# Hybrid decoder block on 8 cores: weight casts given a wait each, pooling sums and merge moved to VectorE, output groups and opening loads put in another order

## The chip, the cores and the metric

One Trainium2 chip, 8 cores, one launch. Every core runs the same program on its own data: four cores share one batch element, and each owns every fourth block of 128 rows. There is no communication between cores. The metric is device time in microseconds (us) of the slowest core.

## The reference

For x of shape (2, 8192, 1024), with all weights float32:

```
h = rmsnorm(x, norm1_g)
u, q, k, v, gl = split(h @ w_in)
ya = causal_multiscale_pool(u, pool_w, pool_scale) @ w_branch_a
yb = differential_attention(rmsnorm(q), rmsnorm(k), v, lam, subln_g) @ w_branch_b
g = sigmoid(gl + gate_b)
x = x + (g0 * ya + g1 * yb) @ w_out
x = x + square(relu(rmsnorm(x, norm2_g) @ w_ff1)) @ w_ff2
```

The pooling takes four groups of 128 channels, with trailing means over 2, 4, 8 and 16 positions, minus the token, then a 128x128 map per group. The attention has 4 heads; a query attends all earlier positions, with two softmaxes that are subtracted, and a linear bias by distance.

## The kernel before, in words

The kernel keeps one instruction list per engine and works out semaphores from declared reads and writes (`Prog.emit`); an instruction stands in its engine's queue where the Python code emits it, and every engine runs its queue in order. All of SBUF is one array, `arena`, and all instructions are recorded at one line (L173), so operations are told apart by shape and by time. A core works through these stages:

**Opening and projection** (0 to 437 us). For 16 groups g of 4 blocks (512 rows): load x (`xkv`), norm it (`norm_pieces`: ScalarE square and rsqrt, VectorE scaling, then eight TensorE transposes), and project to values, keys and, for the core's own block, queries (`proj_pieces`: four V pieces, four K pieces, one Q piece). The weights of V, K and Q are loaded as float32 (`load_wm`) and scaled to bf16 (`conv_wm`) in group 0, by VectorE for V and Q and by ScalarE for K. `sched_AB` puts the norms of the next group between pieces.

**Weight casts.** The feed-forward weights are cast to bf16 in DRAM by 32 DMAs on POOL's queue (`precasts`), 16 for `w_1` and 16 for `w_2`, which stand at steps 10, 24, 38, ... of the attention. Nine casts of other weights (`early`) wait for values of a projection group each. The 32 wait for nothing: `pc` is called with no reads.

**Attention** (437 to 1190 us). 640 steps over (s, h, tile): 256 steps for s=3, then 192, 128 and 64 (steps 0 to 639). A step is up to 4 score matmuls, one ScalarE exp over up to 128x1024, and up to 8 value matmuls; the scores run two steps ahead. Heads end with a chain on VectorE: `fin1` copies the sums out of PSUM, `fin1b`, `fin1c`, `fin1d` combine the two softmaxes, `fin1e` takes the inverse root (ScalarE Ln and Exp for the first four heads, a power on POOL for the rest), `fin2` scales and `fin3` transposes. They are hooked at 1, 2, 3, 4, 7 and 8 steps after the last step of the head.

Between steps, `pump` issues 1 to 4 matmuls of the other branches from a queue of groups: `grp_halo`, `grp_u` (the pooling input), `grp_pm` (the pooling map), `grp_gate`, `grp_br` and `grp_out`. All of them use PSUM bank 7 while the attention lasts, so a group waits until the one before it is evicted. `grp_u` copies its result to `uT` on VectorE, and POOL copies 16 halo columns and adds 1 to 4 times over shifted views of 128x4x144; `grp_pm` finishes the mean on VectorE and multiplies by the map. `grp_br` with br=1 has POOL add the two gated branches into `merged`. The queue is one list from s=3 to s=0.

**Drain** (1190 to 1375 us). What is left of the queue runs without attention: gates, branches and outputs of s=1 and s=0, the pooling input of s=0, and the norms of the feed-forward for the first block. Weights pass through a ring of three buffers: gate and branch weights `wch` (one load for each of 8 `fo`), `wob` (two), `wub`. SP's queue issues all these loads. `grp_out` also stores its result (`x1s<-arena`) and reloads the same buffer (`arena<-xkv`), and that reload waits on SP for the store. In `F4` the order is u0, out, map 0, u1, out, out, map 1, and so on.

**Feed-forward** (1375 to 1806 us), which the change leaves as it is.

## Time and profile before

| what | value |
|---|---|
| median of 3 runs | 1806.38 us (1805.61 to 1810.26) |
| the profiled execution | 1807.49 us |
| its span, on core 3, the slowest of eight (1788.8 to 1806.0) | 1806.0 us |
| PE busy | 1578.0 us (87%) |
| ACT busy | 972.3 us (54%) |
| DVE busy | 621.2 us (34%) |
| POOL busy | 132.7 us (7%) |
| DMA engines, mean | 103 GB/s |

The span runs from the first to the last instruction of the core; the profiled execution adds 1.5 us around it. PE is the TensorE matmul, ACT ScalarE, DVE VectorE, POOL GpSimd, SP the engine that issues most DMAs. A share over the whole span mixes stages with different limits, so the profile is read by stage, by the gaps of PE and by what ended them.

### The profile page before, as it was taken

The page shows a single profiled execution, that of the slowest core. Times are in us where ns is not written, and L with a number is a line of the kernel's source. Part 1 is how long each engine was busy: PE and PEld are TensorE (multiplying, and loading weights), DVE is VectorE, ACT ScalarE, POOL GpSimd, SP SyncE. Part 2 cuts the span into 40 slices and gives each one's busy share as a digit, 9 for nine tenths or more (in the row PEclk, how much of TensorE's full clock was granted, in tenths as well). Part 3 has the DMA queues.
Part 4 walks back from the last instruction along what each step waited for, and adds up shares of the span by engine and source line. Part 5 has one row for each costly group of instructions (what it writes and reads, how often), then busy time and mean ns, then how long its engine had stood idle before and what let it go on. Part 6 is the DMA issues. An engine that isn't in the chain of part 4 may idle for free.

```text
span 1806.0 us, 33393 instructions; the slowest of 8 cores (1788.8 to 1806.0 us)
## 1 busy us (share of the span) xinstructions
PE 1578.0 (87%) x12112; PEld 962.2 (53%) x12112; DVE 621.2 (34%) x1194; ACT 972.3 (54%) x1387; POOL 132.7 (7%) x165
## 2 busy tenths in 40 slices
PE   3798997089998998999888898787799999999999
PEld 1444443045877877777666665543344444444444
DVE  3565554053242113212333235553225134151231
ACT  3676665067999998988667786431113122040120
POOL 0000001000000011011120001212210000000000
PEclk9999999599999999999999999888999999999999
DMA  8345558931342121133443115337645120221102
GB/s 252 101 135 137 135 141 135 124 102 53 142 153 64 25 89 37 42 89 82 117 125 141 36 37 175 129 123 230 190 134 198 47 93 1 70 71 47 48 1 82
DMA packets 77472, 186.49 MB, mean 103 GB/s; under 512 B 38960, under 2 KB 39600, under 8 KB 73136
## 3 DMA queue, kind: packets, MB, share of 16 engines
q1 hardware_dynamic: 75040, 163.25, 28.4%
q0 software_dynamic: 2272, 21.11, 7.9%
q8 instruction: 100, 1.64, 0.4%
q14 instruction: 60, 0.49, 0.1%
HBM read 179.22 MB, written 47.32 MB: 125 GB/s over the span
## 4 chain that ended last, share of the span: by engine, by line
PE 60%; ACT 15%; DVE 8%; issue 6%; DMA 5%; another core or an unknown queue 3%; SPq 1%; DVEq 0%; ACTq 0%; POOL 0%; POOLq 0%
PE psum L173 60%; ACT arena L173 15%; DVE arena L173 8%; DMA x1s<-arena 2%; DMA arena<-xkv 1%; SPq L173 1%; DMA arena<-wch 1%; DVEq L163 0%; ACTq L163 0%; DMA arena<-wub 0%; DMA arena<-g2b 0%; POOL arena L173 0%; DMA arena<-corr 0%; ACT L173 0%
## 5 line engine op out<-in xcount | busy, mean ns | idle before, releaser
L173 PE MATMUL psum<-arena 128*128 128x129 bf16 (+3 forms) x12112 | 1578.0, 290 | 224.1 <-DVE arena L173 150.7
L173 PEld LDWEIGHTS psum<-arena 128*128 128x128 bf16 x12112 | 962.2, 99 | 839.4 <-issue 323.8
L173 ACT ACTIVATE arena<-psum,arena 128x1024 bf16<-128x1024 f32 (+4 forms) x704 | 634.0, 957 | 248.1 <-PE psum L173 205.6
L173 ACT ACTIVATE arena<-psum 128x512 bf16<-128x512 f32 (+1 forms) x288 | 168.8, 593 | 396.1 <-PE psum L173 354.8
L173 DVE SCALAR_TENSOR_TENSOR arena<-psum,arena 128x512 bf16<-128x512 f32 (+1 forms) x240 | 168.9, 710 | 274.8 <-ACT arena L173 199.2
L173 ACT ACTIVATE arena<-arena 128x1 f32<-128x1 f32 (+4 forms) x311 | 168.1, 549 | 123.3 <-DMA arena<-xkv 74.2
L173 DVE COPY arena<-psum 128x1024 bf16<-128x1024 bf16 (+5 forms) x166 | 99.8, 604 | 290.0 <-PE psum L173 233.2
L173 POOL TENSOR_TENSOR arena<-arena 128x512 bf16<-128x512 f32 (+7 forms) x104 | 108.2, 1042 | 808.2 <-DVE arena L173 802.6
L173 DVE SCALAR_TENSOR_TENSOR arena<-arena 128x128 f32<-128x128 f32 (+4 forms) x226 | 101.0, 448 | 43.8 <-POOL arena L173 24.9
L173 DVE TENSOR_SCALAR arena<-arena 128x1024 bf16<-128x1024 f32 (+4 forms) x193 | 92.9, 483 | 63.9 <-ACT arena L173 50.0
L173 DVE SCALAR_TENSOR_TENSOR arena<-arena,psum 128x512 f32<-128x512 f32 x64 | 43.7, 686 | 193.0 <-PE psum L173 187.0
L173 DVE TENSOR_TENSOR arena<-psum,arena 128x512 f32<-128x512 f32 x32 | 22.1, 692 | 196.0 <-PE psum L173 196.0
L173 DVE TENSOR_TENSOR arena<-arena 128x512 bf16<-128x512 f32 (+2 forms) x57 | 38.5, 682 | 61.3 <-ACT arena L173 42.7
L173 DVE CAST arena<-psum 128x512 bf16<-128x512 f32 x64 | 43.7, 682 | 8.6 <-PE psum L173 8.6
L173 POOL COPY arena<-arena 128x64 f32<-128x64 f32 x16 | 3.7, 234 | 386.5 <-DVE arena L173 386.5
L173 DVE TENSOR_SCALAR arena<-psum,arena 128x512 bf16<-128x512 f32 x16 | 12.0, 750 | 41.4 <-PE psum L173 41.4
L173 POOL DMA_DIRECT2D w_b<-w x32 | 16.5, 524 | 0.0
L173 ACT ACTIVATION_READ_ACCUMULATOR arena<-arena 128x1 f32 x82 | 15.4, 188 | 0.0
L173 DVE COPY arena<-arena 64x512 bf16<-64x512 bf16 x32 | 11.0, 343 | 1.6
L173 POOL DMA_DIRECT2D wpb<-pool_w x1 | 0.7, 728 | 115.6 <-DVE arena L173 115.6
L173 POOL DMA_DIRECT2D wch<-w_abc x4 | 2.2, 551 | 83.4 <-DVE arena L173 83.4
L173 POOL DMA_DIRECT2D wob<-w_oc x4 | 2.0, 489 | 83.5 <-DVE arena L173 83.5
(9 smaller groups left out, 15.3 us busy)
## 6 DMA issues: line engine op xcount, KB each, us to landing
arena<-xkv SPq DMA_DIRECT2D x64, 512.0 KB, 4.8
arena<-wch SPq DMA_DIRECT2D x32, 768.0 KB, 5.0
w_b<-w POOLq DMA_DIRECT2D x32, 512.0 KB, 8.1
arena<-w_b SPq DMA_DIRECT2D x32, 512.0 KB, 7.5
arena<-x1s SPq DMA_DIRECT2D x32, 512.0 KB, 4.1
arena<-w_gc SPq DMA_DIRECT2D x8, 1024.0 KB, 7.6
arena<-xkv SPq DMA_DIRECT2D x32, 256.0 KB, 3.6
arena<-wob SPq DMA_DIRECT2D x8, 1024.0 KB, 6.2
```

The costliest lines, as they stand in the source:

```text
L173: return lambda e: getattr(e, name)(*a, **k)
```

## The change

- **Casts.** Every exp of a step now also writes a token (`mark`), and the cast at that step reads it, so POOL issues the DMA when that exp is done. Steps stay 10, 24, 38, ...
- **Pooling.** The halo copies and shifted adds move from POOL to VectorE, held in a list (`dq`); `pump` issues one of them per step, `grp_pm` the rest, the drain two per group. The finished mean gets its own buffer (`o_pl`, where the fourth exp buffer was; three remain). The merge of the branches moves from POOL to VectorE. After the attention, ScalarE instead of VectorE evicts the results of `grp_u` and `grp_pm`.
- **Order of groups.** `F4` becomes out, u0, out, out, u1, map 0, out, out, u2, map 1, ...; each map comes three groups after its input. In s=3 two inputs come before the first map and the pauses ahead of three of the maps go.
- **Head ends.** The chain is spread to 1, 4, 7, 11, 14 and 16 steps (1, 3, 5, 8, 10, 12 for the last heads), the first merged branch of a block may start 18 steps after the head instead of 10, and the fourth head takes its root on POOL.
- **Opening.** x is loaded first; a first ScalarE instruction makes the table load early; half of the second V weights and of the second K weights changes engine; x of group 1 is loaded ahead of the Q weights, whose scaling and use move to group 1.
- **Drain.** The feed-forward norms come at other places, the `w_2` loads every five groups from the sixth instead of every two from the 24th.

```diff
+        t_warm = Tok("warm")
+        P.emit("dve", I("memset", small[:, 92:93], 1.0), writes=[t_warm])
+        P.emit("act", I("activation", out=small[:, 93:94], in_=small[:, 92:93], func=AF.Ln), reads=[t_warm], writes=[t_warm])
...
-        LD[0](); load_wm(0, 0); LD[1](); load_wm(0, 1); LD[2]()
+        A_first = proj_pieces(0)
+        LD[0]()
+        first_consts()
+        load_wm(0, 0); LD[1](); load_wm(0, 1); LD[2]()
...
-        conv_wm(0, wv, 1, "dve")
+        conv_wm(0, wv, 1, "dve", (0, 1))
+        conv_wm(0, wv, 1, "act", (2, 3))
...
             if g == 0:
-                A[2] = both(A[2], B0[3], lambda: conv_wm(1, wk, 0, "act"), lambda: load_wm(2, 0), lambda: load_wm(2, 1))
-                A[3] = both(A[3], lambda: conv_wm(1, wk, 1, "act"))
-                A[5] = both(lambda: conv_wm(2, wq, 0, "dve"), A[5])
-                A[6] = both(lambda: conv_wm(2, wq, 1, "dve"), A[6])
+                L1 = pa_ld[-4:]
+                A[0] = both(NA[2], A[0], L1[0], L1[1])
+                A[1] = both(NA[3], A[1], NB_[2], lambda: conv_wm(1, wk, 0, "act"), lambda: load_wm(2, 0), L1[2])
+                A[2] = both(A[2], NB_[3], lambda: conv_wm(1, wk, 1, "dve", (0, 1)), lambda: conv_wm(1, wk, 1, "act", (2, 3)))
+                A[5] = both(A[5], L1[3], lambda: load_wm(2, 1))
+                first_q = A.pop()
+            if g == 1:
+                A[2] = both(A[2], lambda: conv_wm(2, wq, 0, "dve"))
+                A[3] = both(A[3], lambda: conv_wm(2, wq, 1, "dve"), first_q)
...
-        NPT = 4
+        NPT = 3
+        o_pl = [T0 + 55424, T0 + 56448]
...
-                    P.emit("pool", I("tensor_tensor", out=sb_[j][:, :, lo:144], in0=cur[:, :, lo:144], in1=cur[:, :, lo - k:144 - k], op=ALU.add),
-                           reads=[tcur], writes=[t_s[j]])
+                    def add(j=j, k=k, cur=cur, tcur=tcur):
+                        lo = 2 * k - 1
+                        P.emit("dve", I("tensor_tensor", out=sb_[j][:, :, lo:144], in0=cur[:, :, lo:144], in1=cur[:, :, lo - k:144 - k], op=ALU.add),
+                               reads=[tcur], writes=[t_s[j]])
+                    dq.append(add)
...
-                    P.emit("pool", I("tensor_tensor", out=merged[:, fo, :], in0=gts[gi - 1], in1=gts[gi], op=ALU.add),
+                    P.emit("dve", I("tensor_tensor", out=merged[:, fo, :], in0=gts[gi - 1], in1=gts[gi], op=ALU.add),
...
-            return ([us[0], oo_[0], grp_pm(0), us[1]] + oo_[1:3] + [grp_pm(1), us[2]] + oo_[3:5] + [grp_pm(2), us[3]] + oo_[5:8] + [grp_pm(3)])
+            p_ = [grp_pm(g) for g in range(4)]
+            return [oo_[0], us[0], oo_[1], oo_[2], us[1], p_[0], oo_[3], oo_[4], us[2], p_[1], oo_[5], oo_[6], us[3], p_[2], oo_[7], p_[3]]
...
         def pump(budget):
+            flush_dq(1)
...
+            tl["mark"] = Tok("mark")
             P.emit("act", I("activation", out=PT[pt][:, c0:1024], in_=psum[:, 1024 * sp + c0:1024 * (sp + 1)],
                             func=AF.Exp, scale=SCALE, bias=biasv[:, bc:bc + 1]),
-                   reads=rd + [t_bias], writes=[t_PT[pt]])
+                   reads=rd + [t_bias], writes=[t_PT[pt], tl["mark"]])
...
-            if idx < 4:
+            if idx < 3:
...
-                for off, fn in ((1, fin1b), (2, fin1c), (3, fin1d), (4, fin1e), (7, fin2)):
+                offs = (1, 4, 7, 11, 14, 16) if idx < 11 else (1, 3, 5, 8, 10, 12)
+                for off, fn in zip(offs, (fin1b, fin1c, fin1d, fin1e, fin2)):
...
         for n, pc in enumerate(precasts):
-            at(10 + 14 * n if n < 16 else 262 + 12 * (n - 16), pc)
+            i = 10 + 14 * n if n < 16 else 262 + 12 * (n - 16)
+            at(i, lambda i=i, pc=pc: pc([tiles[i]["mark"]]))
...
-                    g["nb"] = ends[eidx] + 10
+                    g["nb"] = ends[eidx] + 18
...
-            sched.setdefault(24 + 2 * i, []).append(lambda i=i: load_w(1, i // 4, i % 4))
+            sched.setdefault(6 + 5 * i, []).append(lambda i=i: load_w(1, i // 4, i % 4))
```

Three places where the order shifts, as the built programs have it. First POOL's queue from the casts of other weights (`wch`, `wob`) on; `w_b` are the 32 casts, and a row names the engines it waits for. Before:

```order
L173 DMA wch<-w_abc 256x1024 [waits dve] x4
L173 DMA wob<-w_oc 16x16384 [waits dve] x4
L173 DMA w_b<-w 16x16384 x13
L173 COPY arena<-arena 128x4x16 [waits dve,pe,shs,fwr1]
L173 TENSOR_TENSOR arena<-arena 128x4x143 [waits dve,ldx0,act]
```

Now:

```order
L173 DMA wch<-w_abc 256x1024 [waits dve] x4
L173 DMA wob<-w_oc 16x16384 [waits dve] x4
L173 DMA w_b<-w 16x16384 [waits act] x17
L173 TENSOR_TENSOR arena<-arena 128x4 [waits dve]
L173 DMA w_b<-w 16x16384 [waits act] x4
```

Thirteen casts stood behind the ninth early cast with no wait; now every cast waits for ScalarE, and between them POOL has only the small powers of the head ends.

Second ScalarE's queue in the opening, from the norm of the fourth block of x on (`128x1024` with `ldx`: a norm; `128x512` with `lws1`: scaling the K weights). Before:

```order
L173 ACTIVATE arena<-arena 128x1024 [waits ldx0,dve,pe]
L173 ACTIVATE arena<-arena 128x1 [waits act] x2
L173 ACTIVATE arena<-arena 128x512 [waits lws10,ld_c0]
L173 ACTIVATE arena<-arena 128x512 [waits act] x3
L173 ACTIVATE arena<-arena 128x1024 [waits ldx1,dve,pe]
L173 ACTIVATE arena<-arena 128x1 [waits act] x2
L173 ACTIVATE arena<-arena 128x512 [waits lws11]
```

Now:

```order
L173 ACTIVATE arena<-arena 128x1024 [waits ldx0,pe]
L173 ACTIVATE arena<-arena 128x1 [waits act] x2
L173 ACTIVATE arena<-arena 128x512 [waits lws10]
L173 ACTIVATE arena<-arena 128x512 [waits act] x3
L173 ACTIVATE arena<-arena 128x512 [waits lws11,dve]
L173 ACTIVATE arena<-arena 128x512 [waits act]
L173 ACTIVATE arena<-arena 128x1024 [waits ldx1,pe]
```

The norm of the first block of group 1 (`ldx1`) stood ahead of the second half of the K weights; now it stands behind both halves.

Third SP's queue in the drain, at the outputs of s=1, from the load of the first gate weights of s=0 (`wch` into ring buffer 0) on. Before:

```order
L173 DMA arena<-wch 128x3072 [waits rg0,pe]
L173 DMA arena<-xkv 128x512 [waits sx1]
L173 DMA x1s<-arena 128x512 [waits dve]
L173 DMA arena<-xkv 128x512 [waits sx1]
L173 DMA arena<-wch 128x3072 [waits rg1,pe]
L173 DMA x1s<-arena 128x512 [waits dve]
```

Now:

```order
L173 DMA arena<-wch 128x3072 [waits rg0,pe]
L173 DMA arena<-xkv 128x512 [waits sx1]
L173 DMA x1s<-arena 128x512 [waits dve]
L173 DMA arena<-xkv 128x512 [waits sx1]
L173 DMA arena<-w_b 128x2048
L173 DMA x1s<-arena 128x512 [waits dve]
L173 DMA arena<-xkv 128x512 [waits sx1]
L173 DMA x1s<-arena 128x512 [waits dve]
L173 DMA arena<-xkv 128x512 [waits sx1]
L173 DMA arena<-wch 128x3072 [waits rg1,pe]
```

The second gate load of s=0 stood behind one store and two reloads after the first; now it stands behind three stores and four reloads counted from the same place.

## Rows read from the trace of the kernel before

**Rows 1.** Windows: PE, PEld, DVE, ACT, POOL busy; granted clock; DMA share; GB/s

```profile
315.00:360.00 45.00, 0.00 (x0) 0.00 (x0) 0.26 (x1) 0.00 (x0) 0.00 (x0) 0.50 0.99 124
...
694.00:933.00 239.00, 221.98 (x2311) 171.68 (x2312) 62.62 (x155) 197.71 (x213) 35.16 (x43) 0.98 0.36 84
933.00:1099.00 166.00, 146.93 (x1461) 109.54 (x1461) 51.19 (x138) 124.78 (x144) 15.19 (x14) 0.98 0.26 84
1099.00:1190.00 91.00, 71.63 (x607) 48.61 (x608) 54.26 (x140) 47.95 (x64) 18.35 (x20) 0.92 0.47 159
1190.00:1251.00 61.00, 45.35 (x220) 19.95 (x218) 26.86 (x55) 14.18 (x23) 13.53 (x14) 0.91 0.55 171
```

**Rows 2.** The chain that ended last: PE at the Q piece of groups 10, 11, 12

```profile
273.87 2.18 PE psum L173 x33
...
295.22 2.18 PE psum L173 x33
...
372.90 2.18 PE psum L173 x33
```

**Rows 3.** The timeline, POOL: start, us, what; idle before and its releaser

```profile
288.00 6.59 POOL L173 DMA_DIRECT2D w_b<-w  x13
...
696.31 3.88 POOL L173 TENSOR_TENSOR arena<-arena 128x564 f32<-128x564 f32 x3 [0.20 <-POOL arena L173]
```

**Rows 4.** The timeline of the opening, ACT, DVE and PE

```profile
7.66 1.28 ACT L173 ACT_TABLE_LOAD   x1 [7.66 <-DMA arena<-xkv]
...
18.21 2.93 DVE L173 TENSOR_SCALAR arena<-arena 128x512 bf16<-128x512 f32 x5
...
36.39 1.06 ACT L173 ACTIVATE arena<-arena 128x1024 bf16<-128x1024 f32 x1 [10.85 <-DMA arena<-xkv]
...
41.62 8.37 PE L173 MATMUL psum<-arena 128*128 128x512 bf16 x41 [8.02 <-ACT arena L173]
...
59.08 1.24 PE L173 MATMUL psum<-arena 128*128 128x512 bf16 x5 [0.89 <-ACT arena L173]
```

**Rows 5.** The timeline, DVE: `fin1b` at the first and at the fourth head

```profile
500.90 1.81 DVE L173 TENSOR_SCALAR arena<-arena 128x4 f32<-128x4 f32 x5
...
694.98 5.29 DVE L173 TENSOR_SCALAR arena<-arena 128x4 f32<-128x4 f32 x5
```

**Rows 6.** The waits, 437 to 1190 us: total us, times, longest

```profile
ACT arena L173 <- DVE arena L173: 7.2, 4, 4.9
...
PE psum L173 <- DVE arena L173: 37.1, 34, 3.6
```

**Rows 7.** Groups by form, whole span: count, busy us, mean ns, idle before

```profile
L173 DVE TENSOR_TENSOR arena<-arena 128x512 bf16<-128x512 f32 x40 | 27.5, 691 | 18.6 <-DMA arena<-w_gc 15.8
...
L173 POOL TENSOR_TENSOR arena<-arena 128x572 f32<-128x572 f32 x16 | 18.2, 1140 | 114.6 <-DVE arena L173 113.6 <-PE psum L173 1.0
```

**Rows 8.** The timeline of the drain, PE

```profile
1251.65 6.38 PE L173 MATMUL psum<-arena 128*128 128x512 bf16 x16 [9.82 <-DMA arena<-wub]
...
1288.82 6.78 PE L173 MATMUL psum<-arena 128*128 128x512 bf16 x17 [2.96 <-DMA arena<-wch]
...
1300.04 32.97 PE L173 MATMUL psum<-arena 128*128 128x512 bf16 x152 [1.54 <-DMA arena<-wch]
```

**Rows 9.** The timeline of the drain, SP's DMA issues

```profile
1238.45 5.26 SPq L173 DMA_DIRECT2D arena<-hsp  x4
...
1244.83 0.34 SPq L173 DMA_DIRECT2D arena<-wub  x1
...
1258.98 0.32 SPq L173 DMA_DIRECT2D x1s<-arena  x1
...
1283.53 0.32 SPq L173 DMA_DIRECT2D arena<-wch  x1
...
1293.61 0.51 SPq L173 DMA_DIRECT2D x1s<-arena  x1
```

**Rows 10.** The waits of PE, 1251 to 1300 us

```profile
PE psum L173 <- DVE arena L173: 7.0, 4, 2.6
```

More of the change, by code:

```diff
@@ L498, in load_wm, with conv_wm @@
                    writes=[t_stg[i][hk]], stream=f"lws{i}{hk}")
-        def conv_wm(i, w_, hk, eng):
-            for kc in range(4 * hk, 4 * hk + 4):
+        def conv_wm(i, w_, hk, eng, ks=range(4)):
+            for kc in [4 * hk + k for k in ks]:
                 sc = small[:, 28 + kc:29 + kc]
@@ L608, in build_nc @@
                 else:
[L609 removed]
+                    sched_AB(A, NA, NB_, [2, 3, 4, 5] if g < 2 else [0, 1, 2, 3], [4, 5, 6, 7] if g < 2 else [2, 3, 4, 5])
             else:
@@ L686, in build_nc @@
         sb_ = [view(o, [4, 144], F32) for o in o_s]
-        pooled_ = [view(o, [512], BF16) for o in o_s]
+        pooled_ = [view(o, [512], BF16) for o in o_pl]
+        dq = []
         wp = view(o_wp, [4, 128], BF16); gbv = view(o_gb, [16], F32); corrv = view(o_corr, [4, 16], F32)
@@ L808, in grp_u, with flush_dq @@
             return G([mk(kc) for kc in range(8)], fin)
+        def flush_dq(n=99):
+            while dq and n > 0:
+                dq.pop(0)()
+                n -= 1
         def grp_pm(g):
             st = {}
-            nadd = g + 1
-            cj, pj = (nadd - 1) % 2, nadd % 2
-            def pre():
-                P.emit("dve", I("scalar_tensor_tensor", out=pooled_[pj].rearrange("p (b t) -> p b t", t=128), in0=sb_[cj][:, :, 16:144],
-                                scalar=1.0 / POOL_W[g], in1=uT[:, :, 16:144], op0=ALU.mult, op1=ALU.subtract),
-                       reads=[T[f"s{cj}"], T["uT"]], writes=[T[f"s{pj}"]])
             def f():
+                flush_dq()
                 st["b"] = pick()
-                P.emit("pe", I("matmul", bank(st["b"]), lhsT=wp[:, g, :], rhs=pooled_[pj], start=True, stop=True),
-                       reads=[T["wp"], T[f"s{pj}"]], writes=[tb[st["b"]]])
+                P.emit("pe", I("matmul", bank(st["b"]), lhsT=wp[:, g, :], rhs=pooled_[g % 2], start=True, stop=True),
+                       reads=[T["wp"], T[f"pl{g % 2}"]], writes=[tb[st["b"]]])
             def fin():
                 t = lazy("mixed", o_mixed, 4096)
-                P.emit("dve", I("tensor_scalar", out=mixed[:, g, :], in0=bank(st["b"]), scalar1=small[:, 24 + g:25 + g], scalar2=None,
-                                op0=ALU.mult), reads=[tb[st["b"]], t_small], writes=[t])
-            return G([f], fin, pre=pre)
+                if inattn[0]:
+                    P.emit("dve", I("tensor_scalar", out=mixed[:, g, :], in0=bank(st["b"]), scalar1=small[:, 24 + g:25 + g], scalar2=None,
+                                    op0=ALU.mult), reads=[tb[st["b"]], t_small], writes=[t])
+                else:
+                    P.emit("act", I("activation", out=mixed[:, g, :], in_=bank(st["b"]), func=AF.Copy, scale=small[:, 24 + g:25 + g]),
+                           reads=[tb[st["b"]], t_small], writes=[t])
+            return G([f], fin)
         rfo = {}
@@ L1180, in phase3 @@
             pm = [grp_pm(g) for g in range(4)]
-            for g in range(4):
-                pm[g]["rest"] = 12
-            fq.extend([u[0], pm[0], u[1], pm[1], u[2], pm[2], u[3], pm[3]])
+            pm[3]["rest"] = 8
+            fq.extend([u[0], u[1], pm[0], u[2], pm[1], u[3], pm[2], pm[3]])
         at(146, phase3)
@@ L1325, in build_nc @@
                 fn()
-        for k in sorted(sched):
-            for fn in sched[k]:
+            fn = ahead.pop(len(fq), None)
+            if fn and not prio:
                 fn()
+        assert not sched and not ahead
         load_g2()
```

62 lines of the change are left out of this document (36 added, 26 removed).

## The prediction

> **What bounds the kernel now.** The table of the profile says that PE is busy for 87% of 1806.0 us, so some 228 us of its time lie in gaps, and the question is which gaps the change reaches. I read the page's slices first, then the windows view by stage, then the chain of waits and the timeline at each gap.
>
> The slices show one stretch in which nothing runs. From 315 to 360 us PE and ACT are idle while the DMA engines are 99% busy [rows 1]. The chain puts a size on it: PE reaches the Q piece of groups 10, 11 and 12 at 273.87, 295.22 and 372.90 us [rows 2], so one group normally takes 21.35 us and this one took 77.68. **56.3 us** are lost. The cause stands at 288.00 us on POOL [rows 3]: thirteen weight casts are issued in 6.6 us, because they wait for nothing and POOL has nothing else to do until the pooling, and the next x loads queue with them.
>
> The opening has a second gap. ACT stands 10.85 us for the x of group 1 with half of the K weights still to scale behind that norm, and PE stands 8.02 us for ACT before the first K piece at 41.62 [rows 4].
>
> The attention after 694 us is near the PE limit, with PE busy 222 of 239, 147 of 166 and 72 of 91 us, at a granted clock of 0.98, 0.98 and 0.92 [rows 1]. Over the whole attention PE waits 37.1 us for DVE in 34 waits, and ACT waits 7.2 us for DVE in 4 [rows 6].
>
> The drain is a chain through SP and PE. PE stands 9.82 us for `wub` [rows 8], 7.0 us for DVE at the four pooling maps [rows 10], and then for `wch` twice [rows 8]. The feed-forward after it has no gap that the change touches.
>
> **The change part by part.** The sum is made against the profiled execution, 1807.49 us, 1.1 us above the median of the three runs.
>
> *Casts.* Each now waits for the exp of its step, so none can start before 437 us and the burst goes: **-56.3 us**. The work does not vanish. One cast cost 56.3 / 13 = 4.3 us when nothing else could run. Nineteen of the 32 ran in the attention already, where PE's waits are for DVE and ACT and none for a DMA; with the other thirteen the DMA share there rises by 56 us of some 250 in s=3, and from 694 to 1190 us it is 0.26 to 0.47 [rows 1]. I cost them at nothing; what hides them is that slack, and if it is gone they cost up to 4.3 us each (a rival). POOL's queue is what a cast now blocks, and only head-end powers stand behind it, each later than its cast. Bounds: -53 to -58.
>
> *Opening.* The norm of group 1 now stands behind both halves of the K scaling, and x of group 1 is loaded ahead of the Q weights. PE's 8.0 us go. The table load of 1.28 us, which ran after the first x had arrived, is early now. Of the scaling of V, five DVE instructions in 2.93 us or 0.59 each [rows 4], two go to ACT beside it: 1.2. ACT's wait was 2.8 us longer than PE's, and the K pieces behind it were late by that too, until group 1 began at 59.08 [rows 4]. Sum 8.0 + 1.3 + 1.2 + 2.8 = 13.3. The first Q piece only moves by a group, so its price is paid there. The new late one is x of group 1, the last of it after half the Q weights; that bounds the gain below at the 8.0, and above I allow the whole early part, 18. I take **-13**.
>
> *Attention, minus.* The head chain on DVE is spread, so ACT no longer meets a root whose input is not ready: -7 [rows 6]. PE's 37.1 us on DVE come from evictions of the one PSUM bank of the other branches that stand behind 7 us of head chain, from pooling that goes DVE to POOL to DVE, and from head ends proper. The first two kinds go, the third stays. The bounds are 0 and 37; I take 20, a little over half, since the third kind stays. The clock below full speed is worth (1 - clock) times the stretch, 239 x 0.02 + 166 x 0.02 + 91 x 0.08 = 15 us at most [rows 1], and a good part of that lies in gaps already counted: -4.
>
> DVE gets 40 shifted adds and 32 merges. The trace has no such add on DVE. The nearest rows are DVE's 691 ns for 512 columns and POOL's 1140 ns for the 572-column add itself [rows 7]; I take 0.76 us, the DVE row scaled by columns, and 0.69 for a merge: 52 us in all, some 35 of them in the attention, one per step. DVE is busy 54 of 91 us in the last stage at worst [rows 1], so this goes beside PE unless it lands ahead of an eviction, which is why I do not take all 37. The move also pays DVE back: its `fin1b` took 5.29 us while POOL added, against 1.81 alone [rows 5, 3].
>
> The Trainium skill has a rule for it (page "SBUF — State Buffer", section "Who interferes with whom"): a DVE instruction in a two-port mode or with two SBUF inputs shares a port pair with GpSimd, and the later one blocks fully. By that rule POOL's busy time after 694 us, 35 + 15 + 18 us, would have held DVE for up to 69, more than the 52 it now gets, and DVE could not become the bound at all; the trace agrees in this row, with 3.5 us.
>
> *Attention, plus.* The queue moves faster in the change: by the two built orders three gates, one map and one branch, 29 matmuls, that stood behind the attention now stand in it. At 0.217 us (32.97 over 152 [rows 8]) that is +6.3. Sum: -7 - 20 - 4 + 6.3 = **-24** (bounds +6 and -42).
>
> *Drain.* The 29 matmuls go: -6.3. From 1190 to 1251 us PE is busy 45.35 of 61.0 at 0.91 [rows 1]; 9.2 of the idle time is the `wub` wait, which ran to 1251.65, and the remaining 6.4 is the last map, now in the attention, and the head's end; with the clock I take -7. The `wub` wait itself: SP spends 5.26 us on the four `hsp` issues before it gets to `wub` [rows 9], and that stays; but one output group, 8 matmuls or 1.7 us, now runs in the wait, and a weight issue moves behind `wub`: -3. The 7.0 us for DVE at the maps go [rows 10], since three groups lie between input and map. But they are not gained. Each output group costs SP a store and a reload that waits for it, (1293.61 - 1258.98) / 7 = 4.95 us a group [rows 9], against 1.7 on PE, and the load of the second gate weights of s=0, issued at 1283.53 [rows 9], now stands two more such cycles back. From the first pooling input to the second gate weights it took 1288.82 - 1251.65 = 37.2 us [rows 8]; now it is 4.4 to the first store (16 matmuls and an eviction), six cycles of 4.95, and 5.3 to land as before (1288.82 - 1283.53), or 39.4: +2. After it PE needed 11.2 us to the third gate [rows 8] for 25 matmuls or 5.4 us; the third load now follows the second at once: -4. The last merge on DVE instead of POOL: -1. Sum -6.3 - 7 - 3 + 2 - 4 - 1 = **-19** (bounds -6, with only the moved matmuls, and -32).
>
> *Table load, powers, three exp buffers.* The exp two steps ahead writes a buffer whose reader stands before its own scores on PE, so three buffers add no wait. Nothing.
>
> Sum: 1807.5 - 56.3 - 13 - 24 - 19 = 1695.2, or **1695 us**.
>
> **The rivals.**
> *DVE and SP take over.* The 52 us of sums land ahead of evictions, and SP's chain eats the drain. For it: DVE is 60% busy in the last stage [rows 1], SP is the bound at the outputs. Against: one sum a step, and no POOL beside it, which in the one row cost DVE 3.5 us [rows 5]. The attention then gives 0 and the drain only 6: 1807.5 - 56.3 - 13 - 6 = 1732.
> *More than that.* All of PE's DVE waits and the clock come back: 37 + 15 + 7 - 6 = 53 in the attention, 25 in the drain: 1807.5 - 56.3 - 13 - 53 - 25 = 1660. Against: head ends stay serial.
> *The casts' price moves with them.* The thirteen cost 4.3 us each where they are now: 1695 + 56 = 1751. For it: the same bytes on the same engines. Against: nineteen ran there with no wait of PE.
> The Trainium skill has that rule (page "DMA: Bandwidth & Descriptors", section "Issuing engines are not separate DMA queues"): DMAs of all issuers run on the same 16 engines and interleave, so by it a cast's price moves and does not go. The trace agrees in the burst, where SP's x loads stopped for 56 us.
> *Slower.* The same mechanism at full price: each of the 32 casts, one per 14 or 12 steps, holds up a load that PE then waits for, since ring and folded-weight loads share the engines. 32 x 4.3 = 138: 1695 + 138 = 1833. It decides from 26 casts on (112 / 4.3).
> *It does not do what it says.* The exp's token comes early or POOL does not wait, and the burst stays: 1695 + 56 = 1751. The built order shows the wait, so this is small.
>
> **How the numbers follow.** Forecast 0.70; DVE and SP take over 0.15; more 0.07; the casts' price 0.04; slower 0.02; no wait 0.02. The forecast's own bounds, not all at one end together, are 1672 to 1722. The range 1668 to 1734 takes in that and most of the second case. A measurement of this kernel can tell about 0.3%, 5.4 us, from no change. Slower by more is the slower case, 0.02; a cast price between the two cases could end within it, 0.01; faster is the rest, 0.97.
>
> **What would show it.** No stretch of idle engines with DMA at 0.99, casts one by one about every 14 us from 437 us on; the Q pieces 21.35 us apart throughout; the first exp near 368 us (437 less the first two terms); the K pieces from about 30 us; waits of PE on DVE in the attention near 17 us; ACT with no wait of 4 us for a root; the attention near 729 us long, the drain near 166; in the drain no waits at the maps but a wait of 10 us or more for `wch` after the first two gates of s=0. The prediction is wrong if PE waits for DMAs in the attention, or if its waits on DVE there stay above 30 us.

## The result and the profile after

The changed kernel takes **1755.34 us** (median), the kernel before 1808.32 in the same comparison: ratio 0.970, 95% interval 0.967 to 0.973. The direction was right and the size was not: 1695 was forecast, and 1755 lies outside the range. The profiled execution took 1750.83 us; its slowest core is core 4, where the page of the kernel before shows core 3. Times are medians of all runs and ratios leave out runs in which the cores of one die had a lower granted clock (one of the changed kernel's four, at 1965.01 us); without those no median here is more than 1.5 us lower.

The head of the page of the changed kernel:

```profile
span 1749.3 us, 33089 instructions; the slowest of 8 cores (1734.4 to 1749.3 us)
...
PE 1558.4 (89%) x11943; PEld 963.5 (55%) x12112; DVE 652.7 (37%) x1280; ACT 977.2 (56%) x1394; POOL 42.8 (2%) x74
```

PE's idle time went from some 228 us to 191. Where from, the windows view tells (the stages of [rows 1], at their new places: the burst's old stretch, the quarters s=2, 1 and 0 of the attention, the start of the drain):

```profile
315.00:360.00 45.00, 39.72 (x294) 22.06 (x300) 24.16 (x38) 30.84 (x65) 0.00 (x0) 1.00 0.24 71
646.00:896.00 250.00, 226.41 (x2309) 175.87 (x2348) 73.08 (x180) 199.14 (x213) 12.19 (x20) 0.97 0.40 94
896.00:1048.00 152.00, 141.11 (x1436) 107.89 (x1457) 54.59 (x150) 124.39 (x144) 4.05 (x4) 1.00 0.26 88
1048.00:1142.00 94.00, 70.12 (x603) 48.20 (x613) 53.26 (x151) 50.01 (x67) 4.03 (x4) 0.95 0.37 124
1142.00:1201.00 59.00, 46.47 (x194) 19.58 (x197) 26.87 (x59) 11.98 (x19) 2.11 (x3) 0.88 0.64 216
```

The burst is gone: PE is busy 39.7 of 45 us where it did nothing. But s=2 takes 250 us in place of 239 and s=0 94 in place of 91; only s=1 gained, 152 for 166. Part of what s=2 lost is work that moved into it: its weight loads, one per matmul, are 2348 for 2312 (the count behind PEld's busy time), some 8 us at the forecast's 0.217 us each. POOL now issues the casts one by one, each behind an exp (timeline, POOL):

```profile
392.40 0.49 POOL L173 DMA_DIRECT2D w_b<-w  x1 [105.64 <-ACT arena L173]
406.87 0.49 POOL L173 DMA_DIRECT2D w_b<-w  x1 [13.99 <-ACT arena L173]
```

The waits of the attention (442 to 1142 us, from the first head's end on; total, times, longest), which answer to [rows 6]. Those start a head earlier, which changes little: the kernel before has 37.0 us in 33 waits from 500 us on.

```profile
PE psum L173 <- DVE arena L173: 49.8, 36, 5.7
...
DVE arena L173 <- DMA arena<-corr: 7.7, 1, 7.7
...
ACT arena L173 <- DVE arena L173: 1.0, 3, 0.6
```

ACT's waits for DVE fell from 7.2 to 1.0 us, as forecast. PE's for DVE rose from 37.1 to 49.8, where 17 were forecast and anything above 30 was to show the prediction wrong. The longest of each place stand in PE's timeline, here with those of the opening and of the drain:

```profile
20.89 6.99 PE L173 MATMUL psum<-arena 128*128 128x512 bf16 x24 [3.56 <-ACT arena L173]
...
62.07 11.21 PE L173 MATMUL psum<-arena 128*128 128x128 bf16 x73 [5.12 <-DVE arena L173]
...
521.57 41.30 PE L173 MATMUL psum<-arena 128*128 128x129 bf16 x511 [5.71 <-DVE arena L173]
...
583.35 10.55 PE L173 MATMUL psum<-arena 128*128 128x256 bf16 x102 [4.60 <-DVE arena L173]
...
878.59 12.20 PE L173 MATMUL psum<-arena 128*128 128x512 bf16 x100 [3.83 <-DVE arena L173]
...
1190.45 25.24 PE L173 MATMUL psum<-arena 128*128 128x512 bf16 x105 [5.12 <-DMA arena<-wub]
...
1233.08 6.53 PE L173 MATMUL psum<-arena 128*128 128x512 bf16 x17 [17.39 <-DMA arena<-wch]
```

`wub` answers to the 9.82 us of [rows 8] and cost half; `wch`, 2.96 there, now costs 17.39 (13.4 to 17.4 by core).

**The stages, over the cores.** One table serves all runs. It is taken from the profiled execution of each kernel, over its eight cores: the marker is the median time of the first 128x64 instruction of DVE in the opening (the lambda sums, at the start of the third group); a head's end is its reciprocal on DVE; "casts" is from the median marker to the median first head's end, where the burst lay; the other two are medians of a core's own stretch: "attention" first to last head's end; "drain" from there to the end of the span.

| kernel | marker | casts | attention | drain | time, us | ratio to before (95%) |
|---|---|---|---|---|---|---|
| before | 82.7 | 405.0 | 688.7 | 618.4 | 1808.32 | 1 |
| changed | 79.2 | 358.8 | 699.0 | 603.0 | 1755.34 | 0.970 (0.967 to 0.973) |
| e1 tie alone | 83.1 | 360.7 | 693.7 | 618.8 | 1766.96 | 0.977 (0.973 to 0.981) |
| e2 change without tie | 80.0 | 422.6 | 694.5 | 604.4 | 1818.19 | 1.006 (1.004 to 1.008) |
| e3 own sums only | 79.6 | 358.9 | 677.4 | 605.0 | 1726.53 | 0.955 (0.951 to 0.958) |
| e4 reload later | 78.9 | 359.1 | 701.7 | 605.5 | 1754.32 | 0.970 (0.967 to 0.974) |
| e5 = e3 + Q later | 74.4 | 359.7 | 677.5 | 605.4 | 1724.89 | 0.954 (0.951 to 0.958) |
| e6 = e3 + halving later | 79.5 | 359.3 | 670.3 | 603.9 | 1721.45 | 0.953 (0.949 to 0.956) |
| e7 = e3 + own store count | 80.1 | 359.1 | 674.9 | 591.4 | 1714.68 | 0.949 (0.946 to 0.953) |
| e8 = e5 + e6 + e7 | 73.9 | 360.0 | 670.3 | 592.6 | 1702.74 | 0.943 (0.939 to 0.946) |
| e9 = e3 + Q behind a K piece | 77.6 | 360.2 | 677.4 | 604.2 | 1728.40 | 0.956 (0.953 to 0.958) |
| e10 = e6 + e7 + e9 | 78.0 | 360.1 | 669.0 | 591.5 | 1708.82 | 0.945 (0.943 to 0.947) |
| e11 = e3, head ends close | 79.9 | 358.8 | 682.7 | 603.9 | 1735.97 | 0.960 (0.957 to 0.962) |
| e12 = e3, sums on POOL | 79.2 | 359.3 | 677.1 | 607.9 | 1735.78 | 0.960 (0.957 to 0.963) |
| e13 = e3 + chunk tracking | 73.5 | 360.0 | 677.6 | 604.4 | 1724.36 | 0.953 (0.950 to 0.956) |
| e14 = e10 + chunk tracking | 69.9 | 360.2 | 671.1 | 593.6 | 1699.75 | 0.939 (0.936 to 0.941) |
| e15 = e3, pooling leads | 79.6 | 358.6 | 677.5 | 607.1 | 1731.10 | 0.959 (0.957 to 0.962) |

Each ratio is to runs of the kernel before on the same chip. The time is that of the slowest core, so the stages need not add up to it. The quarter s=3 below is the stretch from the first to the fourth head's end, each later quarter the four heads behind it. In the kernel before, the first head's end lies at 484.7 to 500.6 us by core, and the slowest core, 3, is the one that the burst hit hardest. On core 3 itself the change gave -4.5, -57.9, +11.7 and -8.2 us, together the 58.9 from 1806.0 to 1747.1. Forecast were -13, -56.3, -24 and -19. By the medians of the table it gave -3.5, -46.2, +10.3 and -15.4.

### The profile page after: what moved, and what is told of

Same layout as the page of the kernel before. It is cut to its first block, busy times and chain, and to the rows that moved or that the text cites. A ratio compares the mean times of both kernels' runs of the same rounds, so it can differ in the third digit from the quotient of the medians.

```text
span 1749.3 us, 33089 instructions; the slowest of 8 cores (1734.4 to 1749.3 us)
## 1 busy us (share of the span) xinstructions
PE 1558.4 (89%) x11943; PEld 963.5 (55%) x12112; DVE 652.7 (37%) x1280; ACT 977.2 (56%) x1394; POOL 42.8 (2%) x74
## 4 chain that ended last, share of the span: by engine, by line
PE 60%; ACT 19%; issue 7%; DVE 7%; DMA 5%; SPq 1%; another core or an unknown queue 1%; ACTq 0%; DVEq 0%; POOL 0%; POOLq 0%
PE psum L173 60%; ACT arena L173 19%; DVE arena L173 7%; DMA x1s<-arena 2%; DMA arena<-xkv 1%; SPq L173 1%; DMA arena<-wch 1%; DMA arena<-wub 0%; ACTq L163 0%; DMA arena<-corr 0%; DMA arena<-g2b 0%; DVEq L163 0%; ACT L173 0%; SPq L163 0%
## 5 line engine op out<-in xcount | busy, mean ns | idle before, releaser
L173 PE MATMUL psum<-arena 128*128 128x129 bf16 (+3 forms) x11943 | 1558.4, 288 | 187.0 <-DVE arena L173 107.4
L173 DVE TENSOR_TENSOR arena<-arena 128x512 bf16<-128x512 f32 (+6 forms) x133 | 91.0, 687 | 109.0 <-ACT arena L173 81.1
L173 DVE TENSOR_SCALAR arena<-arena 128x1024 bf16<-128x1024 f32 (+4 forms) x194 | 84.3, 435 | 73.6 <-ACT arena L173 52.7
L173 DVE SCALAR_TENSOR_TENSOR arena<-arena 128x128 f32<-128x128 f32 (+4 forms) x226 | 95.6, 423 | 37.6 <-POOL arena L173 18.0
L173 DVE SCALAR_TENSOR_TENSOR arena<-arena,psum 128x512 f32<-128x512 f32 x64 | 43.5, 686 | 160.2 <-PE psum L173 156.1
L173 POOL TENSOR_TENSOR arena<-arena 128x1 f32<-128x1 f32 (+1 forms) x29 | 21.9, 754 | 678.2 <-DVE arena L173 678.2
L173 POOL DMA_DIRECT2D w_b<-w x32 | 15.8, 495 | 551.2 <-ACT arena L173 551.2
L173 DVE COPY arena<-arena 64x512 bf16<-64x512 bf16 (+1 forms) x48 | 12.2, 254 | 14.8 <-ACT arena L173 11.8
L173 ACT ACTIVATION_READ_ACCUMULATOR arena<-arena 128x1 f32 x82 | 15.4, 188 | 0.0
L173 DVE DVE_READ_ACCUMULATOR arena<-arena 128x1 f32 x66 | 5.5, 83 | 0.0
L173 POOL DMA_DIRECT2D wch<-w_abc x4 | 2.2, 552 | 83.1 <-DVE arena L173 83.1
## 6 DMA issues: line engine op xcount, KB each, us to landing
arena<-w_gc SPq DMA_DIRECT2D x8, 1024.0 KB, 10.8
```

The lines of the kernel that those rows point to most:

```text
L173: return lambda e: getattr(e, name)(*a, **k)
```

## The experiments

**e1 and e2: the tie.** In e1 the kernel before gets the tie and nothing else; e2 is the changed kernel without it.

```
-            at(10 + 14 * n if n < 16 else 262 + 12 * (n - 16), pc)
+            at(i, lambda i=i, pc=pc: pc([tiles[i]["mark"]]))
```

> The kernel before with one part of the change alone: each of the later weight casts waits for the exponentials of its attention step. Theory A (the tie is the whole gain of the change, everything else in it nets to nothing): the stall of the thirteen casts goes, 44 to 57 us by core, the time comes out at 1750 to 1762, level with the changed kernel to within 8 us. Theory B (the tie is worth less than the page of the slowest core says, because that core lost 13 us more in the burst than the seven others, and the drain pays the rest): 1765 to 1775, over 10 us behind the changed kernel.

> The changed kernel with the casts' waits taken out and all else kept. Theory A: the burst is back, POOL issues w_b x13 in one stretch, TensorE idles some 45 to 57 us in it, and the time is the old one, 1800 to 1812. Theory B: the rest of the change keeps a gain of 15 us or more in the opening and the drain, 1780 to 1795.

e1 came out at 1767, on the numbers of theory B. Core 3 gave back exactly the forecast 56.3 us up to the first head's end (500.6 to 444.3), but the seven others had 41 to 45 to give, and another core was the slowest afterwards. The attention grew by 5 us, with s=3 at 200.7 for 194.4. e2, at 1818, is beyond both theories: the burst is back and larger, with seventeen casts, since POOL's queue no longer holds sums between them.

```profile
285.17 8.48 POOL L173 DMA_DIRECT2D w_b<-w  x17
```

By stages e2 gains 2.7 us at the marker and 14.0 in the drain, and loses 17.6 in the burst and 5.8 in the attention. So the tie is worth some 40 us alone and 63 beside the other parts, whose own burst is the larger one; these gain in the opening and the drain together some 17 us, as theory B has it, and lose in the attention what neither theory had. The next runs ask why.

**e3: the sums are not one a step.** The timeline of DVE in the changed kernel, at the last pooling group of a quarter:

```profile
872.65 0.69 DVE L173 COPY arena<-psum 128x512 f32<-128x512 f32 x1 [4.88 <-PE psum L173]
873.45 0.20 DVE L173 COPY arena<-arena 128x64 f32<-128x64 f32 x1
873.75 3.24 DVE L173 TENSOR_TENSOR arena<-arena 128x572 f32<-128x572 f32 x4
877.09 0.69 DVE L173 SCALAR_TENSOR_TENSOR arena<-arena 128x512 bf16<-128x512 f32 x1
877.70 0.75 DVE L173 TENSOR_SCALAR arena<-psum,arena 128x512 bf16<-128x512 f32 x1
```

Eviction of the group, halo, four adds and the difference stand in one row, 4.9 us, and only then comes the eviction of a map (the last line). That map is the one of the group before. Its sums had long been done, but `grp_pm` begins with `flush_dq()`, which issues everything in the list, and what is in it is the group that has just ended. The background work has one PSUM bank in the attention (`pick()` gives 7), so PE's next piece waits for that eviction: the 3.83 us at 878.59. The edit:

```
+                dq_g[0] = g
                 dq.append(halo)
...
-                flush_dq()
+                if dq_g[0] == g:
+                    flush_dq()
                 st["b"] = pick()
```

> The changed kernel, in which the pooling matmul of a group issues the waiting VectorE sums only if they are its own, so that the next group's sums do stay one a step. Theory A (in the changed kernel a pooling matmul issues the whole chain of the next group, 2.4 to 5 us of VectorE, ahead of its own eviction, and TensorE waits for the one PSUM bank that the background work has): the PE waits of 4.60, 3.03, 2.20, 2.71 and 3.83 us behind DVE go down to under 1 us each, the clock of 823:895 comes back from 0.91, and the time falls by 12 to 22 us, to 1733 to 1743. Theory B (the heads are bound by ScalarE's exponentials, and what TensorE waits is given back): under 5 us, 1750 to 1755.

The time fell by 28.8 us, more than expected; the attention's median fell by 21.6. The same place in e3:

```profile
856.85 0.69 DVE L173 COPY arena<-psum 128x512 f32<-128x512 f32 x1 [4.88 <-PE psum L173]
857.64 0.20 DVE L173 COPY arena<-arena 128x64 f32<-128x64 f32 x1
858.17 0.75 DVE L173 TENSOR_SCALAR arena<-psum,arena 128x512 bf16<-128x512 f32 x1 [0.33 <-PE psum L173]
858.84 3.23 DVE L173 TENSOR_TENSOR arena<-arena 128x572 f32<-128x572 f32 x4
863.58 0.69 DVE L173 SCALAR_TENSOR_TENSOR arena<-psum,arena 128x512 f32<-128x512 f32 x1 [1.51 <-PE psum L173]
...
857.90 10.95 PE L173 MATMUL psum<-arena 128*128 128x256 bf16 x112 [0.34 <-DVE arena L173]
```

The map's eviction runs ahead of the adds and PE's wait is 0.34 us. Quarter s=2 goes from 249.0 to 235.1 us, below the 237.7 of before, and PE's waits for DVE in the attention go from 49.8 to 34.2. Of the five waits that the expectation names, the 4.60 us fell to 2.03 and the others to 1.25 or less. The granted clock rose with it: the same 2340 matmuls of s=2 keep PE busy 230.0 us at 0.97 in the changed kernel and 224.3 us at 1.00 in e3 (medians of the cores).

**e6: a halving that waits for two small loads.** The timeline of DVE in the changed kernel, second head:

```profile
520.62 0.17 DVE L173 TENSOR_SCALAR arena<-arena 128x16 f32<-128x16 f32 x1 [7.74 <-DMA arena<-corr]
```

`load_small` issues three small loads and at once, on DVE, the halving of the gate biases. It reads `gate_b` alone, but the loads share a semaphore, and `Prog.emit` waits for the last DMA issued on one, here `corr`. DVE stood 7.74 us there (2.8 before), the attention's mask and the head's end behind it, and PE 5.71. The table of DMA issues (KB, us to land) shows the two loads slower than before. The kernel before, its wait (437 to 1190 us) and its loads (500 to 760):

```profile
DVE arena L173 <- DMA arena<-corr: 2.8, 1, 2.8
...
arena<-corr SPq DMA_DIRECT2D x1, 32.0 KB, 3.3
arena<-gate_b SPq DMA_DIRECT2D x1, 8.0 KB, 2.6
```

The changed kernel (440 to 700):

```profile
arena<-corr SPq DMA_DIRECT2D x1, 32.0 KB, 7.2
arena<-gate_b SPq DMA_DIRECT2D x1, 8.0 KB, 6.2
```

Casts now run in the same stretch, and the DMA share of these stretches is 0.38 for 0.24. The tie alone brings it: in e1 the loads take 7.8 and 8.3 us and DVE waits 7.9.

```
-            P.emit("dve", I("tensor_scalar", out=gbv, ...))
+        def halve_gb(): ...
+        at(156, halve_gb)
```

> The kernel of e3 with the halving of the gate biases on VectorE issued 20 attention steps after their load instead of right behind it. Theory A (VectorE stands 7.7 to 10.1 us for these 64 and 256 byte rows, which land late since the casts are spread over the same stretch, with the attention's mask and the root mean square queued behind it): the wait of DVE for corr goes, PE's wait of 5.7 to 8.1 us behind DVE in the second head of s=3 goes under 2 us, its clock in 504:570 comes back from 0.95, and the time is 1715 to 1721. Theory B (the head is bound by ScalarE): under 3 us.

The attention fell by 7.1 us to 670.3, s=3 from 198.9 to 192.3, the time by 5.1 (to 0.5 us above theory A's range), and DVE's wait for `corr` is gone. The waits of its attention:

```profile
PE psum L173 <- DVE arena L173: 23.8, 27, 3.4
```

That is below the 37.1 of the kernel before, and 7 us above the 17 of the forecast.

**e4 and e7: SyncE in the drain.** The DMA issues of SP in the changed kernel ahead of the second gate weights of s=0:

```profile
1215.45 0.38 SPq L173 DMA_DIRECT2D x1s<-arena  x1
1220.61 0.33 SPq L173 DMA_DIRECT2D arena<-xkv  x1
1221.03 0.39 SPq L173 DMA_DIRECT2D x1s<-arena  x1
1226.54 0.33 SPq L173 DMA_DIRECT2D arena<-xkv  x1
1227.03 0.32 SPq L173 DMA_DIRECT2D arena<-wch  x1
```

From a store to the reload behind it 5.2 and 5.5 us pass; from store to store it is 5.2 on average (six groups, 1196.85 to 1227.92). Issuing the reload one group later should end this:

```
-                load_xr(n + 4)
+                if n > 0:
+                    load_xr(n + 3)
```

> The changed kernel, with the reload of an output tile issued one output group later, so that SyncE does not wait out the store just issued before it. Theory A (the second gate weights of the last quarter are late because they queue on SyncE behind eight pairs of store and reload, 5 us a pair): the 17.4 us wait of PE for arena<-wch goes to under 6 us, the clock of 1215:1260 comes back from 0.77, and the time falls by 12 to 22 us. Theory B (the weights are late by the DMA engines' own load, share 0.65): the wait stays above 12 us and the gain is under 5 us.

No gain; the wait on the slowest core was 11.8 us, and 11.8 to 15.5 by core, where the changed kernel has 13.4 to 17.4. That decides nothing between the theories, since the pairs still took 5 us: all stores of a quarter count on one semaphore, and a wait on it is for the last store issued, not for the tile's own. e7 gives every tile its own count as well:

```
-                  writes=[t_x1d[s][blk]], stream=f"sx{s}")
+                  writes=[t_x1d[s][blk]], stream=f"sx{k}")
```

> The kernel of e3 with the reload one output group later (as in e4) and each output tile's stores counted on a semaphore of their own, so that a reload waits for its own tile's store and not for the last one issued. Theory A (SyncE's pairs of 5 us hold back the second gate weights of the last quarter; e4 left them at 5 us because the wait was for the newest store all the same): a pair takes 2 to 3.5 us, PE's wait for arena<-wch of 15.8 us goes under 6 us, and the time is 1708 to 1718. Theory B (landing is limited by the DMA engines): wait above 10 us, 1722 to 1728.

The SP issues and PE's wait in e7:

```profile
1193.68 0.65 SPq L173 DMA_DIRECT2D x1s<-arena  x1
1196.56 0.33 SPq L173 DMA_DIRECT2D arena<-xkv  x1
1197.05 0.32 SPq L173 DMA_DIRECT2D arena<-wch  x1
...
1202.13 5.96 PE L173 MATMUL psum<-arena 128*128 128x512 bf16 x17 [5.68 <-DMA arena<-wch]
```

From store to reload it is 2.9 us, from store to store 3.4 on average (six groups), the drain is 13.6 us shorter by the median and the time 11.9. The wait is 5.7 here but 5.7 to 7.8 by core (12.1 to 15.8 in e3), so most of it went and theory A holds in the main: the pairs were what held the weights back. The count by tile was not run without the later reload.

**e5, e9 and e13: the opening.** e5 and e9 move the first group's Q projection; e9 also gives half of the Q weights' second half to ScalarE. In e5 and e8 the projection stands behind the write of the third group's activations to the same buffer and so projects those, with the same instructions: they serve for their times alone.

```
-  A[3] = both(A[3], lambda: conv_wm(2, wq, 1, "dve"), first_q)
+  A[3] = both(A[3], lambda: conv_wm(2, wq, 1, "dve"))                        # e5
+  A[6] = both(A[6], first_q)
+  A[3] = both(A[3], lambda: conv_wm(2, wq, 1, "dve", (0, 1)), lambda: conv_wm(2, wq, 1, "act", (2, 3)))   # e9
+  A[4] = both(A[4], first_q)
```

> The kernel of e3 with the first group's Q projection put back behind three more pieces of the second group, so that TensorE has K pieces to do while VectorE scales the Q weights. Theory A (the opening's early gain is lost in this wait: PE idles 4.9 to 5.1 us and its clock is 0.66 in 55:65): the wait goes under 2 us, the first 128x64 marker of the third group comes 4 to 7 us earlier than the 79 to 84 us of e3, and the time is 1719 to 1723. Theory B (the opening is bound by the arrival of x and weights, and what is saved is waited for at the next block): no change, 1724 to 1729.

> The kernel of e3 with the first group's Q projection one K piece later (before the third group's activations overwrite the first's) and half of the Q weights' second half scaled on ScalarE. Theory A (VectorE's scaling holds TensorE 4.9 to 5.1 us in the opening): the wait goes under 2.5 us, the third group's 128x64 marker comes at 73 to 77 us in place of 79 to 84, and the time falls 2 to 6 us, to 1720 to 1725. Theory B (the next block of x is waited for instead): marker unchanged, no gain.

e5 brought the marker forward by 5.2 us and the time by 1.6, short of theory A's range; e9 brought 2.0 and no gain in time, and PE still waits 3.61 us, now for ACT. In e9 ACT stood 5.2 to 5.7 us for DVE ahead of its half of the scaling. The changed kernel has the same rows (timeline, ACT):

```profile
19.21 2.48 ACT L173 ACTIVATE arena<-arena 128x512 bf16<-128x512 f32 x3 [3.90 <-DVE arena L173]
...
33.48 2.48 ACT L173 ACTIVATE arena<-arena 128x512 bf16<-128x512 f32 x3 [6.38 <-DVE arena L173]
```

The two engines scale one after the other, because all eight chunks of a weight are written under one token. e13 gives each chunk its own, in the reading matmuls too:

```
-        t_wm = [M.tok(o, 8192, "wm") for o in o_wm]
+        t_wm = [[M.tok(o + 1024 * kc, 1024, "wm") for kc in range(8)] for o in o_wm]
```

> The kernel of e3, with the scaled projection weights tracked by chunk of 128 rows instead of as one block of eight, so that ScalarE's chunks do not wait for VectorE's and a matmul waits for its own chunk alone. Theory A (in the changed kernel the two engines scale one after the other: ACT stands 3.9 us and 5.9 us behind DVE at 18 and 32 us, and PE 3.6 us behind ACT): ACT's scaling starts with DVE's, PE's wait of 3.56 us at 20 us goes under 1.5 us, its wait of 4.9 to 5.1 us for the Q weights under 3 us, the third group's 128x64 marker comes 3 to 7 us earlier than the 79 to 84 us of e3, and the time is 1720 to 1724. Theory B (the second block of x, which lands at 12 to 13.5 us, sets the opening): marker within 2 us of e3, no gain.

The marker came 6.1 us earlier, at 73.5; the time fell by 2.2, to the slow edge of theory A's range. PE's waits of 3.56 us for ACT and of 4.9 to 5.1 us for the Q weights are gone; from 17 to 75 us its longest is 1.55. ACT's scaling then waits for its weights alone:

```profile
16.71 1.33 ACT L173 ACTIVATE arena<-arena 128x512 bf16<-128x512 f32 x2 [1.01 <-DMA arena<-w_qkv]
```

So the opening was held by the tracking, as theory A says. Why the slowest core sees so little of it was not tested; the drain differs by up to 11 us from core to core in e3 (599.8 to 610.9), so another core can be the slowest.

**e8, e10 and e14: together.**

> The kernel of e3 with the edits of e5, e6 and e7 together. If the three gains are separate stalls they add up: 1697 to 1708. If each only uncovers the next wait: over 1714.

> The kernel of e3 with the edits of e6, e7 and e9 together. If the stalls are separate: 1698 to 1708, level with e8. If they cover each other: over 1712.

> The kernel of e10 (own sums, later halving, store counted by tile and later reload, Q projection behind a K piece with both engines scaling) with the tracking by chunk of e13. Theory A: 4 to 8 us under e10, 1701 to 1705, with ACT's wait of 5.2 to 5.7 us for DVE before the Q weights gone. Theory B: level with e10, 1706 to 1710.

e8 is 23.8 us under e3, more than its three parts by their times (1.6, 5.1 and 11.9). Averaged over the cores of all runs used, where the slowest does not decide, the three give 5.2, 8.0 and 12.7 us and e8 24.1: the stalls are separate and their repairs add up. e10, without e5's gain, is 6 us above e8 and 0.8 outside its range. e14 is 9.1 under e10, beyond theory A, where the tracking alone gave 2.2 in e13; with it the two engines also scale the Q weights side by side. **e14 is the best version**: 1699.75 us, 0.939 of the kernel before, and faster than the changed kernel by 56. Its marker lies at 69.5 to 70.6 us on all cores, its opening gain is 12.8.

**e11, e12 and e15: which part of the change carries the attention.** Each undoes one part in e3; e11 also gives the fourth head's root back to ScalarE.

```
-  offs = (1, 4, 7, 11, 14, 16) if idx < 11 else (1, 3, 5, 8, 10, 12)     # e11
+  offs = (1, 2, 3, 4, 7, 8)
-  P.emit("dve", I("tensor_tensor", out=sb_[j] ...     # e12, and the merge
+  P.emit("pool", I("tensor_tensor", out=sb_[j] ...
-  return [oo_[0], us[0], oo_[1], oo_[2], us[1], p_[0], ...     # e15
+  return [us[0], oo_[0], p_[0], us[1]] + oo_[1:3] + [p_[1], ...
```

> The kernel of e3 with the five parts of a head's end issued at the steps of the kernel before (1, 2, 3, 4, 7 and 8 behind the last step), and the fourth head's root on ScalarE again. Theory A (the spread over 16 steps is what gives VectorE room for sums and merges, and ScalarE no wait of 5 us for the root): 8 to 20 us slower than e3, PE's waits for DVE grow by 10 us or more. Theory B (the sums' own order was all that mattered): within 4 us of e3.

> The kernel of e3 with the pooling's additions and the merge's addition back on POOL, where they queue among casts that wait for their step. Theory A (an addition takes 1.14 us there in place of 0.69 and stands behind casts that hold POOL, so the tie needs the move): the pooling matmuls wait for POOL, the time is 8 to 25 us above e3. Theory B (the background work has slack and POOL's waits are hidden): within 4 us of e3.

> The kernel of e3 with the order of the background work at the outputs as in the kernel before: each quarter's pooling group first, its map one output group later. Theory A (leading with the output groups is what the third quarter of the attention gained, 152 us in place of 166, since a map now finds its sums ready): with the old order the map issues its own sums in one go, PE's waits for DVE grow by 8 us or more, and the time is 8 to 20 us above e3. Theory B (the gain there comes from work that moved to another place): within 4 us of e3, with the quarter still near 152 us. In the drain the second gate weights stand two output groups earlier on SyncE, so there the wait of 15.8 us should fall to about 5 by either theory, 5 to 10 us to the good.

The spread, with the fourth head's root, is worth 5.3 us of the attention and 9.4 of the time (e11). That is theory A's time but not its mechanism: PE's waits for DVE are the same (32.5 us against 32.2 in e3, medians of the cores), and its waits for ACT grow from 17.2 to 21.3. The sums' engine is worth nothing in the attention, 677.1 against 677.4, where PE waits 2.0 us for POOL, and 2.9 in the drain. The time rose by 9.2, on theory A's numbers, but averaged over the cores it rose by 5.2 (by 5.7 in e11), so over a third of it is the slowest core's alone. The order of outputs and maps (e15) is worth nothing in the attention either and 2.1 in the drain; the time is 4.6 above e3, between the two theories. PE's waits in the drain of e15:

```profile
1168.75 1.87 PE L173 MATMUL psum<-arena 128*128 128x512 bf16 x4 [9.40 <-DMA arena<-wub]
...
1206.75 3.83 PE L173 MATMUL psum<-arena 128*128 128x512 bf16 x17 [1.50 <-DMA arena<-wch]
...
1220.22 36.89 PE L173 MATMUL psum<-arena 128*128 128x512 bf16 x180 [6.47 <-DMA arena<-wch]
```

The second gate weights came earlier (1.50 us of wait for 15.80), as expected, but the third then cost 6.47 and `wub` 9.40 for 5.16, and the waits for DVE at the maps are back (2.00, 1.02 and 2.37): the 5 to 10 us to the good did not come.

The quarter s=1 had gained 13 us. It holds the same matmuls before and after, 1468 by the median of the cores, so no work moved out of it. PE's waits there, before (933 to 1099 us) and now (896 to 1048):

```profile
PE psum L173 <- DVE arena L173: 12.0, 12, 3.6
...
PE psum L173 <- DVE arena L173: 2.8, 8, 1.2
```

Undoing any one part gave back at most 3.1 us (e15, 156.1; e11, 155.4; e12, with the hop through POOL back, 153.2), so which of them makes it is **left open**: they may cover the same waits, or it is a part that no run undid, such as the mean's own buffer.

## Why the prediction failed

Casts. The step "-56.3" was right on the core it was read from: 56.3 in e1, 57.9 in the changed kernel. What it left out is that the page is that of the slowest core. The burst cost the median core 44 us (487.7 to 443.8 in e1), so this term alone was worth 39.6 of time (e1). That casts cost nothing in the attention was nearly right: 5 us in e1. The Trainium skill (page "DMA: Bandwidth & Descriptors", section "Issuing engines are not separate DMA queues") says that DMAs of all issuers run on the same 16 engines and interleave; that a cast's price would then move and not go was my reading of it, and of the 56 us of that rival some 6 came back in s=3. DVE's wait for two small loads grew by 5.1 of them (2.8 to 7.9 us in e1).

Opening, "-13", measured 3.5 on the median core. The step that failed is that two of V's scaling instructions "go to ACT beside" DVE's, and the same for the K weights: they ran behind them, by one token for a whole weight (ACT's waits of 3.90 and 6.38 us). And "its price is paid there" of the moved Q piece left out that its weights' scaling, 4.5 us on DVE, now stood directly ahead of it (PE 5.12 us). With the chunks tracked, Q behind a K piece and half of its second half on ACT the opening gave 12.8 (e14).

Attention, "-24", measured +10.3, the largest miss. ACT's root was right (7.2 to 1.0 us), and so was the "+6.3" for moved matmuls in kind: s=2 holds 33 more (2340 for 2307 by the median of the cores). The price of an add was right too, 753 ns measured for 572 columns against 0.76. "One per step" was wrong: I took it from the hook in `pump` and did not follow the `flush_dq()` at the head of `grp_pm`, which makes it the group's whole chain at once, 21.6 us (e3). The halving behind late loads is 7.1 more (e6), a wait whose transfers I had costed at nothing. With both mended the attention gains 18.4. What holds the 5.6 us still missing was not tested; PE's waits for DVE are still 23.8 us where 17 were forecast.

Drain, "-19", measured 15.4 on the median core and 8.2 on core 3. The mechanism was named, with a wait of 10 us or more for the second gate weights, and its size was off. The term counts from the end of the `wub` wait to those weights: 37.2 us before, 39.4 forecast, "+2". Measured are 42.6 (1190.45 to 1233.08) on core 4 and 40.6 on core 3, and the median went from 36.2 (the seven cores that wait there) to 41.3, +5. The wait for `wub`, forecast 3 shorter, is 4.7 shorter from page to page and 8 in the median (12.8 to 4.5). With stores counted by tile and the reload later the drain gains 27.0 (e7).

The rival "DVE and SP take over" (1732) named both mechanisms, at 0.15, though it too gave the attention 0 and not +10. I gave it too little, because I argued DVE's load as a share of busy time, and what decided was the order in which it got its work. On core 3 the four terms miss by 8.5, -1.6, 35.7 and 10.8 us, together 53.4: 1695.2 + 53.4 = 1748.6, which is that core's 1747.1 with the 1.5 us that lie outside the span. By the medians of the cores they miss by 9.5, 10.1, 34.3 and 3.6. That e14 comes to 1700, near the forecast, is in part luck: its casts give 44.8 and its attention 17.6, both less than forecast, and its drain 24.8, more.

The Trainium skill's port rule (page "SBUF — State Buffer", section "Who interferes with whom") still agrees with a row: in e12, with sums on POOL, `fin1b`'s form on DVE takes 249 ns on average against 200 in the changed kernel. But it decided nothing: I had used it to argue that DVE could not become the bound, and e12's attention is the same to 0.3 us in the median.

## What to carry to other kernels

When a change says "one a step", find every place that empties the list; an issue order is only as spread as its greediest flush, and with a single PSUM bank behind it each burst is a wait of PE. Follow each dependency to the grain at which it is tracked (a token for a whole weight, a semaphore for a whole quarter's stores): two engines, or a store and a reload, that look parallel in the code may run one after the other. And where a stall differs from core to core, as the burst did (41 to 56 us), price it on the median core as well as on the slowest, since the next slowest core takes over.

## What the runs showed that was not expected

One program lost 41 to 45 us to the same burst on seven cores and 56 on the eighth (before against e1, core by core). Two loads of 8 and 32 KB take 2.6 and 3.3 us to land in one stretch (DMA share 0.24) and 6.2 and 7.2 in another with more DMA traffic (0.38), long enough to stop DVE. And the granted clock came back where gaps were closed: in 35:65 us the changed kernel had 0.85 to 0.94 of full speed on average, with PE idle 4.9 to 5.1 us in one piece, and e14, whose longest wait there is 2.1 us, 1.00 on every core; in 823:895 us it went from 0.91 to 1.00 with e3.
